# A third home for the last head pair's Q and K weights, mask factors loaded ahead of the V reload, and four weight conversions moved

**Profiler page.** The page is one execution under the profiler, slowest core; times in us unless marked ns, Lnnn a source line. Parts: engine busy times, 40 slices in busy tenths (PEclk is TensorE's granted clock), DMA queues, the critical chain, the costliest instruction groups (busy, mean ns, idle before and its releaser), DMA issues.

```text
span 1188.3 us, 20817 instructions; the slowest of 8 cores (1183.2 to 1188.3 us)
## 1 busy us (share of the span) xinstructions
PE 1112.1 (94%) x7304; PEld 564.6 (48%) x7304; DVE 742.6 (62%) x1230; ACT 528.9 (45%) x797; POOL 128.8 (11%) x227
## 2 busy tenths in 40 slices
PE   3799999999879899999999999889999999999996
PEld 2376556665445344544444444434444444444442
DVE  5857777777747643765455457877783248774416
ACT  5528877788846764122211234663431033332021
POOL 0000000001101431000000002540000021000002
PEclk9899999999989999999999999999999999999998
DMA  8559877788722517968777878965557459648433
GB/s 232 146 135 173 149 153 135 155 148 148 110 48 41 87 18 108 117 159 225 198 188 177 230 207 262 311 227 162 151 178 241 143 186 289 198 145 258 164 107 142
DMA packets 95336, 197.55 MB, mean 166 GB/s; under 512 B 39169, under 2 KB 55681, under 8 KB 90370
## 3 DMA queue, kind: packets, MB, share of 16 engines
q1 hardware_dynamic: 86082, 154.28, 42.4%
q0 software_dynamic: 9152, 41.95, 23.5%
HBM read 194.11 MB, written 56.62 MB: 211 GB/s over the span
## 4 chain that ended last, share of the span: by engine, by line
PE 81%; DVE 5%; ACT 4%; issue 4%; DMA 4%; POOL 2%; SPq 0%; DVEq 0%; ACTq 0%; POOLq 0%
PE pst L195 81%; ACT sb_Et L629 2%; DMA sb_gfin<-gains 1%; DMA sb_wva<-w_va 1%; DMA sb_xt<-x 1%; PE pst L199 1%; POOL sb_st L978 1%; POOL sb_st L980 1%; DVE sb_hx L1181 1%; ACT sb_Lr L700 1%; DVE sb_xn L491 0%; DVE sb_sn L1179 0%; DVE sb_xo L992 0%; ACT sb_junk L484 0%; DVE sb_PT L641 0%
## 5 line engine op out<-in xcount | busy, mean ns | idle before, releaser
L629 ACT ACTIVATE sb_Et<-pst 128x1024 bf16<-128x1024 f32 (+1 forms) x160 | 150.3, 973 | 44.7 <-PE pst L195 30.4
L195 PE MATMUL pst<-sb_r,sb_hid 128*128 128x512 bf16 x640 | 139.1, 379 | 0.0
L641 DVE TENSOR_TENSOR sb_PT<-sb_Et,sb_EB 128x1024 bf16<-128x1024 bf16 (+2 forms) x200 | 110.2, 568 | 38.9 <-ACT sb_Et L629 25.4
L195 PE MATMUL pst<-sb_hT,sb_wqk 128*128 128x512 bf16 x512 | 125.8, 392 | 0.9 <-DVE sb_hT L497 0.9
L195 PE MATMUL pst<-sb_merged,sb_r 128*128 128x512 bf16 x512 | 121.4, 379 | 1.2 <-DVE sb_tp L990 1.2
L926 ACT ACTIVATE sb_sg<-pst,sb_small 128x512 f32<-128x512 f32 x64 | 44.0, 687 | 172.7 <-PE pst L195 120.0
L195 PE MATMUL pst<-sb_hT,sb_wg 128*128 128x512 bf16 x512 | 116.7, 379 | 0.0
L1074 ACT ACTIVATE sb_sn<-pst 128x512 f32<-128x512 f32 x96 | 57.0, 597 | 106.3 <-PE pst L195 105.9
L195 PEld LDWEIGHTS pst<-sb_r,sb_hid 128*128 128x128 bf16 x640 | 62.6, 98 | 75.5
L195 PE MATMUL pst<-sb_TB,sb_r 128*128 128x512 bf16 x384 | 94.7, 384 | 0.3 <-DVE sb_hid L1077 0.3
L195 PEld LDWEIGHTS pst<-sb_merged,sb_r 128*128 128x128 bf16 x512 | 50.0, 98 | 61.6 <-issue 2.1
(11 more groups left out here) (117 smaller groups left out, 1600.4 us busy)
## 6 DMA issues: line engine op xcount, KB each, us to landing
w_bf<-w POOLq DMA_DIRECT2D x32, 512.0 KB, 9.5
sb_PB<-w_bf SPq DMA_DIRECT2D x32, 512.0 KB, 6.5
w_comb<-sb_PB SPq DMA_DIRECT2D x32, 512.0 KB, 7.0
sb_r<-w_comb SPq DMA_DIRECT2D x32, 512.0 KB, 3.7
sb_r<-w_comb SPq DMA_DIRECT2D x16, 1024.0 KB, 5.0
sb_r<-w_bf SPq DMA_DIRECT2D x32, 384.0 KB, 3.7
sb_r<-w_bf SPq DMA_DIRECT2D x12, 1024.0 KB, 5.0
sb_xt<-x SPq DMA_DIRECT2D x16, 512.0 KB, 13.0
```

What stands on the lines that cost most here:

```text
L195: e.matmul(out, lhsT=l, rhs=r, start=st, stop=sp, skip_group_check=True))
L629: P.act(lambda e: e.activation(out=et[:, :, 0:W], in_=psall[:, sb:sb + 2, 0:W], func=AF.Exp, scale=0.125), 2 * W, [], [et.key()], [sb, sb ...
L641: P.dve(lambda e: e.tensor_tensor(out=o, in0=i0, in1=i1, op=ALU.mult), n, rk, [pt.key()], rate=2, name="mask")
```

**Timings so far.**

| what | before |
|---|---|
| median of 3 runs | 1188.21 us (1187.93 to 1189.23) |
| profiled execution, its own time | 1189.85 us |
| its span on the slowest core (core 3) | 1188.3 us |
| spans of the 8 cores | 1183.2 to 1188.3 us |
| PE busy | 1112.1 us, 94% |
| DVE, ACT, POOL busy | 742.6, 528.9, 128.8 us |
| chain that ended last | PE 81%, DVE 5%, ACT 4%, issue 4%, DMA 4% |

**Task.**

```python
# one batch element per core: x is (2048, 1024); q, k, v_b: 16 heads of 64
h = rms_norm(x, norm_mix_pre)
u_a, v_a, q, k, v_b, g_a, g_b = split(h @ w_in)
# branch A: per chunk of 128 tokens, a causal 128 x 128 mix for each of 8 channel groups
v = layer_norm(gelu(v_a), ln_v_g, ln_v_b)
y_a = gelu(u_a) * (tril(w_s) @ v + b_s)
# branch B: every head under (window, dilation) = (128, 1), (512, 4), (2048, 16)
#   p = exp(q k / 8 - slope * distance), masked; outputs weighted by the denominators
y_b = dilated_attention_mixture(q, k, v_b)
merged = sigmoid(g_a + b_0) * (y_a @ w_a_proj) + sigmoid(g_b + b_1) * (y_b @ w_b_proj)
x = x + rms_norm(merged @ w_out, norm_mix_post)
h = rms_norm(x, norm_ffn_pre)
x = x + rms_norm(square(relu(h @ w_ff1)) @ w_ff2, norm_ffn_post)
```

**Change tried.** The Q/K weights of the last head pair go to a new buffer at 64 KB (where the staged V of the even pairs lies, 64 to 76 KB) and are requested in head pair 6 by priority; the mask factors of the next head pair are requested at priority b0 - 10 and no longer b0 + 50; head pair 5 requests no conversions, the first four gating blocks one each; the wva loads have an earlier priority; the gathered tiles hTc use the same places in another order.

```diff
--- before.py
+++ after.py
@@ -425,6 +425,7 @@
     KT0 = [buf(f"KT0_{i}", (128 + 4 * i) * K, [2048]) for i in range(2)]
     KT1 = [buf(f"KT1_{i}", (136 + 4 * i) * K, [2048]) for i in range(2)]
     wqk = [buf(f"wqk{i}", (144 + 4 * i) * K, [8, 256]) for i in range(2)]
+    wqk.append(buf("wqk2", 64 * K, [8, 256]))
     wvb = [buf(f"wvb{i}", (152 + 4 * i) * K, [8, 256]) for i in range(2)]
     EB = [buf(f"EB{i}", 160 * K + 2560 * i, [2, 640]) for i in range(2)]
     NP0, NP12 = 9, 5
@@ -459,7 +460,7 @@
               [gbc.key((512 * hf, 512 * hf + 512))], [6 + hf])
 
     def load_wqk(hp, prio, after=None):
-        d = hp % 2
+        d = hp % 2 if hp < NHP - 1 else 2
         P.dma("pool", lambda e: e.dma_start(out=wqk[d][:].rearrange("p k c -> p (k c)"), in_=wqk_d[hp]), 1e6, f"wqk{d}", [],
               [wqk[d].key()], prio=prio, after=after)
 
@@ -526,8 +527,9 @@
                 P.prio = pos(i, 8)
                 i += 1
                 bk = pbank()
-                P.pe([(ps(bk), wqk[d][:, kc, 128 * j:128 * j + 128], hT[:, kc, 512 * w:512 * w + 512], kc == 0, kc == 7, 512, False)
-                      for kc in range(8)], [wqk[d].key(), hTw[w]], [bk])
+                wq = wqk[d if hp < NHP - 1 else 2]
+                P.pe([(ps(bk), wq[:, kc, 128 * j:128 * j + 128], hT[:, kc, 512 * w:512 * w + 512], kc == 0, kc == 7, 512, False)
+                      for kc in range(8)], [wq.key(), hTw[w]], [bk])
                 kk = dst[d].key((512 * w, 512 * w + 512))
                 P.dve(lambda e, bk=bk, dst=dst, w=w: e.tensor_copy(out=dst[d][:, 512 * w:512 * w + 512], in_=ps(bk)), 512, [], [kk], [bk])
                 if dst is KT:
@@ -713,9 +715,11 @@
     for hp in range(NHP):
         b0 = hp * T
         if hp < NHP - 1:
-            load_eb(hp + 1, b0 + 50, anchor[0] or gate[15])
-            if hp < NHP - 2:
+            load_eb(hp + 1, b0 - 10, anchor[0] or gate[15])
+            if hp < NHP - 3:
                 load_wqk(hp + 2, b0 + 60)
+            elif hp == NHP - 2:
+                load_wqk(hp + 1, b0 - 30)
             pv_ = hp // 2 + 1
             if pv_ < 4:
                 if hp % 2 == 1 or hp == 0:
@@ -726,7 +730,7 @@
             p1t = [s_job(hp, 1, [(c, 2 * n2), (c, 2 * n2 + 1)], b0 + (8 + 3 * c + n2) * 5 - 15) for n2 in range(2)]
             p2t = s_job(hp, 2, [4 * c + a for a in range(4)], b0 + (10 + 3 * c) * 5 - 15)
             pv_class(hp, c, p0t, p1t, p2t, b0 + (11 + 3 * c) * 5)
-            if hp < 6:
+            if hp < 5:
                 P.prio = b0 + (11 + 3 * c) * 5 + 1
                 conv.pop(0)()
             if c == 0 and hp < NHP - 1:
@@ -747,14 +751,14 @@
     bst = [buf(f"bst{i}", 187 * K + 64 * i, [16], F32) for i in range(4)]
     epsc = buf("epsc", 187.5 * K, [16], F32)
     gv = [buf(f"gv{i}", (188 + 4 * i) * K, [1024], F32) for i in range(2)]
-    hTc = [buf(f"hTc{i}", o * K, [8, 128]) for i, o in enumerate((64, 66, 68, 70, 92, 104, 160, 198, 200, 202))]
+    hTc = [buf(f"hTc{i}", o * K, [8, 128]) for i, o in enumerate((68, 70, 92, 104, 160, 64, 66, 198, 200, 202))]
     tmpm = [buf(f"tmpm{i}", (196 + i) * K, [512]) for i in range(2)]
 
     M0 = 800.0
     P.prio = M0 - 100
     for q in range(4):
         P.dma("pool", lambda e, q=q: e.dma_start(out=wva[:, 2 * q:2 * q + 2, :].rearrange("p k c -> p (k c)"), in_=wva_d[q]), 1e6, f"wva{q}",
-              [], [wva.key((2 * q, 2 * q + 2))], prio=M0 - 80 + q)
+              [], [wva.key((2 * q, 2 * q + 2))], prio=M0 - 180 + q)
     P.dma("sp", lambda e: e.dma_start(out=wsTf[:], in_=wsT_d[:, :]), 0.5e6, "c3", [], [wsTf.key()])
     P.dma("sp", lambda e: e.dma_start(out=maskt[:], in_=mask_d[:, :]), 64e3, "c4", [], [maskt.key()])
     P.dma("sp", lambda e: e.dma_start(out=BS[:], in_=bs_d[0:1, :].partition_broadcast(128)), 0.5e6, "c5", [], [BS.key()])
@@ -847,9 +851,8 @@
             P.act(lambda e, bk=bk, g=g, w=w: e.activation(out=yaT[:, g, 512 * w:512 * w + 512], in_=ps(bk), func=AF.Gelu_apprx_tanh), 512, [],
                   [yaT.key(g, (512 * w, 512 * w + 512))], [bk])
         anchor[0] = P.ops[-1]
-        if conv:
-            P.prio = U0 + 10 * g + 4
-            conv.pop(0)()
+        P.prio = U0 + 10 * g + 4
+        conv.pop(0)()
         for n4 in range(4):
             P.prio = U0 + 10 * (g + 4) + 5 + n4
             bk = (6, 7)[gctr[0] % 2]
@@ -937,6 +940,9 @@
                                                                     op=ALU.add), 512, [m.key(), s_[1].key()],
                   [merged.key(cb, (512 * w, 512 * w + 512))])
             prep(it, G0 + 20 * cb + 5 * w - (6 if it else 0), anchor[0])
+        if conv:
+            P.prio = G0 + 20 * cb + 12
+            conv.pop(0)()
 
 
     xo = [buf(f"xo{i}", o * K, [1024], F32) for i, o in enumerate((176, 180, 144, 48, 52, 56, 60))]
```

**Estimate beforehand.** Around 330 us the kernel was taken as bound by TensorE, whose instructions run in fixed order. Gain 9.7 less 3 us lost gives 6.7 us, so about 1181.5 us, 80% range 1176.5 to 1187.

**Outcome.** The edit hardly moved the run time (-0.3%).

| what | before | after |
|---|---|---|
| median | 1189.03 us (12 runs) | 1185.35 us (12 runs) |
| ratio after / before, with 95% interval | | 0.997 (0.9962 to 0.9978) |
| profiled execution, its own time | 1189.85 us | 1185.17 us |
| its span on the slowest core | 1188.3 us (core 3) | 1183.6 us (core 4) |
| spans of the 8 cores | 1183.2 to 1188.3, mean 1185.5 | 1178.9 to 1183.6, mean 1181.6 |

The kernel is 0.3% (3.7 us) faster; 0.56% (6.7 us) was forecast. A median here counts every execution, also the rare slow one in which some cores run at a lower clock, and a ratio counts the fast ones alone, so the two can differ a little.

A forecast was written before the change was run, and what follows sets the result against it.

The forecast's parts named there:

- the third home: Last head pair's Q/K weights in a new buffer, so V weights arrive before the hole: frees 7.8, at best 9.7 us, on core 3.
- The hole: TensorE near 330 us: 6.14 us wait for gating V weights, then eight matmuls in 3.57 us where eight take 1.89 to 1.90.
- The late Q/K weights: New home free only near 297 us, projection starts near 305 instead of 296.9: 2 to 3 us lost.
- The tiles' places: Fewer early buffers for the gathered tokens: perhaps another 0.5 us lost.
- The wait that stays: The 3.18 us wait before 389.43 was expected to stay.
- Conversions in gating: Moving four conversions into gating should cost nothing, since TensorE is full there.
- The way to the other side: Late Q/K weights block TensorE about 10 us, hole moves to 300 us, half-clock restart: about 1192 us; slower 0.09.
- The slowest core: Core 3's gain lies on the chain setting the end; cores 1 and 4, with shortest spans, gain about 4 us less.

**Why the prediction was right or wrong.**

**The cause of the measured outcome.** The gain hangs on the four conversions of MLP weights that left head pair 5. Moved alone, on the kernel before, they gave a ratio of 0.996 (0.9946 to 0.9974), no less than the whole change with 0.997 (0.9962 to 0.9978). The whole change with the conversions put back gave 1.0005 (0.9994 to 1.0017), the mask factors alone 1.0013 (1.0002 to 1.0024). Before, a conversion requested at 315 us was in flight together with the last quarter of the V weights, the V reload and the mask factors, and these three took 12 to 21 us to land. With the conversions moved alone they took 6.5 to 12 us, and TensorE waited 0.9 to 1.6 us for the weights and no longer 3.6 to 6.1.

**The wrong step.** The forecast said that the third home, the new buffer for the last head pair's Q/K weights, frees 7.8 to 9.7 us on the slowest core and that moving the conversions should cost nothing, which gave them no share in the gain. The hole was read rightly, as a wait for a transfer requested at 319.78 us that took 14.23 us. But both numbers were put down to the home, the late request and the long flight alike. The conversions made the long flight, and once it takes 7 us the home has little left to mend: 0.9 to 1.6 us of wait, and on half of the cores the half-clock matmuls behind it. And the home brings its own cost. The change without its home, with the gathered token tiles back in their old places, took 1183.11 us; with a home at 64 KB and the same tiles it took 1190.15 us, and attention was 3.3 us longer on the mean of the cores. With a home at 60 KB, filled early, it took 1182.89 us, no better than without one.

**The late Q/K weights, the term that was too small.** The forecast had them requested near 297 us, the projection starting near 305, and 2 to 3 us lost. The times were right within about a microsecond (requested at 298.27, started at 305.71), the loss was not: with the home at 60 KB, which is free all along, and a request at 279.6 us, attention was 4.3 us shorter than in the change and the kernel took 1180.7 us against 1189.31, ratio 0.9934. In the forecast's own sum, taken on the mean of the cores, this nearly closes the account. The wait was 4.8 us there and not 6.14; with 1.7 us for the half-clock matmuls and the score wait of 1.94 us that makes 8.4 us to be freed, as an estimate. Less the 4.3 us it leaves 4.1 us, and attention was 3.7 us shorter.

**The tiles' places.** The forecast put 0.5 us on having fewer early places for the gathered tiles. There is indeed a stretch with 4.6 us of waits near 345 us, but with the old places back it only moved to 374 and 384 us, and attention with the u products took 1.7 us longer. This term had the wrong sign, by little on the mean of the cores; the time of the slowest core then lost the whole gain (1190.15 us).

**The wait that stays.** The forecast kept the 3.18 us wait for a gathered tile at the end of attention. It went away, because tiles left over filled it, and it came back (3.39 us) when the tiles had their old places.

**Conversions in gating.** They cost nothing there, as forecast: from the last u product to the last gating product on the attention output all cores took 239.9 us on the mean, 239.8 before.

**The way to the other side.** The forecast named late Q/K weights that stop TensorE with a half-clock restart. In the change itself the wait for them is 0.6 us on core 4, the slowest of the profiled execution, and under 0.3 us on the others. With the conversions put back it was 4.3 and 4.9 us on two cores, with the half-clock restart, and the gain was lost: the danger was real, and the moved conversions kept it away.

**The slowest core.** The forecast took the hole of core 3 as the hole of the metric. The mean of the cores' spans fell by 3.9 us (1185.5 to 1181.6), and which core is slowest changes from run to run. It also put the gain on cores 1 and 4 about 4 us lower, from the busy time between 326 and 336 us; but that window mostly shows that the hole ends 4 us sooner there. The waits themselves are 3.7 and 3.6 us, 2.5 less than on core 3.

**What was luck.** The measured time lies inside the stated range, yet not for the stated reason: without the moved conversions, which the forecast gave no part in the gain, the same kernel took 1190.38 us.

**What to carry to other kernels.**

When a wait for a transfer stands on the chain, split it in two before choosing the cure: how late it was requested, and how much longer it flew than others of its size. For the second, list everything that was in flight beside it, on every queue; work with slack (here conversions that gating took for nothing) is the first thing to move. A new home for data costs if it can only be filled late (here 4.3 us of attention); and filler saved in one place is missing in the next, so look for the hole again further on.

**What the runs showed of the hardware.**

In the kernel before, one conversion (512 KB written, 1 MB read by the program) was in flight with three other large transfers. Without it, with SyncE's transfers in the same order, the V reload of 768 KB took 6.5 to 8.7 us on the 8 cores and not 14.1 to 21.0, the mask factors 7.9 to 12.0 us and not 16.5 to 21.2, the V weights 6.5 to 7.3 us and not 11.7 to 14.2, on two different queues. The Trainium skill, page "DMA: Bandwidth & Descriptors", section "Queues, rings and completion order", says that each DMA engine round-robins between the queue rows that have work, packet by packet. The traces fit this: transfers of GpSimd's and SyncE's queues slow down together, though only GpSimd's queue held the conversion. The turns of single packets are not seen in them. That landing takes about twice as long is more than the share of the conversion's bytes, and no run here tells why.

The slowest core lies further above the mean in some kernels than in others, for no reason that the runs show. With the tiles back in their old places the mean of the cores over 8 executions was 1182.3 us, 2.7 below that of before (1185.0 over 13), yet the slowest core was at 1187.5 us on average, and at 1187.6 before. In the profiled execution of that kernel core 0 lost its time in the output projection, in a wait that core 3 does not have (core 1 has one of 2.07 us there):

```profile
746.34 2.89 PE L195 MATMUL pst<-sb_wout,sb_merged 128*128 128x512 bf16 x8 [4.49 <-DVE sb_tp L996]
```

Why this falls on one core and not on the others stays open. A saving on the mean of the cores is therefore not always seen in full in the metric.
